# Cross attention and the joints of a two-layer transformer kernel, ordered by token tiles

**Trace summary.** How to read it: one execution, slowest core, us unless ns; L and a number is a source line. 1 busy time by engine, 2 the same in 40 slices (tenths; PEclk the granted TensorE clock), 3 DMA queues, 4 the chain that set the end, 5 groups by cost and what they waited for, 6 DMA issues and landing times.

```text
span 661.0 us, 10864 instructions; the slowest of 8 cores (655.7 to 661.0 us)
## 1 busy us (share of the span) xinstructions
PE 577.7 (87%) x4206; PEld 476.8 (72%) x4206; DVE 424.8 (64%) x794; ACT 326.1 (49%) x587; POOL 38.4 (6%) x52
## 2 busy tenths in 40 slices
PE   2989999999988889999999999989799881777774
PEld 2979999998777679999999888868598541222221
DVE  2669667897577497988888754476552349633433
ACT  4687542385567586665655643476234521211112
POOL 1000000000000000000000000000000004233220
PEclk9989999999989989999999999979989996555555
DMA  8944656425345137978866678548838985999995
GB/s 253 305 136 136 193 181 198 137 65 183 120 124 186 58 128 227 299 280 284 278 233 192 191 230 305 165 132 264 261 132 292 291 287 161 329 344 340 338 347 184
DMA packets 36127, 145.26 MB, mean 220 GB/s; under 512 B 3944, under 2 KB 5224, under 8 KB 31852
## 3 DMA queue, kind: packets, MB, share of 16 engines
q1 hardware_dynamic: 28224, 102.94, 48.8%
q0 software_dynamic: 4752, 33.56, 14.9%
q10 hardware_dynamic: 3100, 8.07, 3.8%
HBM read 144.41 MB, written 1.19 MB: 220 GB/s over the span
## 4 chain that ended last, share of the span: by engine, by line
PE 68%; DMA 14%; DVE 10%; ACT 4%; issue 3%; SPq 0%; DVEq 0%; ACTq 0%; POOLq 0%
PE ring L687 11%; PE ring L690 11%; PE ring L691 11%; DMA sb_experts<-experts,sb_area 10%; PE acc L687 6%; PE acc L691 5%; PE acc L690 5%; DMA sb_raw<-wstream 4%; PE acc L874 3%; PE ring L1429 1%; PE ring L1061 1%; PE ring L722 1%; DVE sb_halves L2010 1%; PE acc L1409 1%; PE ring L1000 1%
## 5 line engine op out<-in xcount | busy, mean ns | idle before, releaser
L1494 ACT ACTIVATE sb_halves<-sb_raw 128x1024 fp32r<-128x1024 f32 x132 | 137.1, 1059 | 110.3 <-PE ring L687 57.7
L2010 DVE TENSOR_TENSOR sb_halves<-sb_raw,sb_halves 128x1024 fp32r<-128x1024 f32 x132 | 157.5, 1223 | 47.4 <-ACT sb_halves L1494 45.7
L687 PE MATMUL ring<-sb_XH,sb_halves 128*128 128x256 f32 x552 | 158.4, 287 | 3.5 <-DVE sb_halves L2010 3.4
L690 PE MATMUL ring<-sb_XL,sb_halves 128*128 128x256 f32 x552 | 156.9, 284 | 0.0
L691 PE MATMUL ring<-sb_XH,sb_halves 128*128 128x256 f32 x552 | 156.8, 284 | 0.0
L687 PEld LDWEIGHTS ring<-sb_XH,sb_halves 128*128 128x128 f32 x552 | 106.5, 193 | 6.7 <-issue 6.3
L691 PEld LDWEIGHTS ring<-sb_XH,sb_halves 128*128 128x128 f32 x552 | 106.6, 193 | 0.0
L690 PEld LDWEIGHTS ring<-sb_XL,sb_halves 128*128 128x128 f32 x552 | 106.5, 193 | 0.0
L1409 PE MATMUL acc<-sb_xrows,sb_row_hot 64*128 64x512 f32 x64 | 38.6, 705 | 36.3 <-DVE sb_area L2598 32.2
L2598 DVE SCALAR_TENSOR_TENSOR sb_area<-sb_experts,acc 128x1024 f32<-128x1024 f32 x28 | 34.1, 1221 | 43.4 <-DMA sb_experts<-experts,sb_area 40.2
L1409 PEld LDWEIGHTS acc<-sb_xrows,sb_row_hot 64*128 64x128 f32 x64 | 16.1, 309 | 62.5 <-DVE sb_area L2598 42.0
(11 more groups left out here) (411 smaller groups left out, 980.9 us busy)
## 6 DMA issues: line engine op xcount, KB each, us to landing
sb_raw<-wstream SPq DMA_DIRECT2D x132, 512.0 KB, 5.4
sb_area<-wstream SPq DMA_DIRECT2D x46, 512.0 KB, 7.2
sb_whole<-wstream SPq DMA_DIRECT2D x14, 512.0 KB, 6.9
sb_area<-gains ACTq DMA_DIRECT2D x3, 512.0 KB, 6.5
sb_area<-consts SPq DMA_DIRECT2D x1, 1510.0 KB, 21.0
sb_area<-mem ACTq DMA_DIRECT2D x1, 1024.0 KB, 15.5
relvec<-relrow ACTq DMA_DIRECT2D x1, 1024.0 KB
sb_keys<-keys ACTq DMA_DIRECT2D x1, 1024.0 KB, 11.6
```

What stands on the lines that cost most here:

```text
L687: ins = mm(out, w[0], x[0], start=first, stop=False)
L690: mm(out, w[0], x[1], start=False, stop=False)
L1494: A(hi[:, r, :], raw[:, r, :], ACT.Copy).then_inc(S("hi_ready"), 1)
L2010: tt(lo[:, r, :], raw[:, r, :], hi[:, r, :].bitcast(F32), ALU.subtract).then_inc(S("lo_ready"), 1)
```

**Timings so far.**

| what | value |
|---|---|
| median of 3 timed runs | 663.9 us (662.88, 663.90, 664.05) |
| span of the profiled execution, slowest core | 661.0 us |
| spans of the 8 cores | 655.7 to 661.0 us |
| TensorE matmul busy | 577.7 us, 87% |
| VectorE busy | 424.8 us, 64% |
| ScalarE busy | 326.1 us, 49% |
| TensorE's share of the chain that ended last | 68% |

**Reference program.**

```python
def rmsnorm(x, gain):
    x32 = x.astype(jnp.float32)
    y = x32 * lax.rsqrt(jnp.mean(x32 * x32, axis=-1, keepdims=True) + RMS_EPS)
    return (y * gain.astype(jnp.float32)).astype(x.dtype)

# CROSS_HEADS = 4, CROSS_HEAD_DIM = 128, D_FF = 2816
def memory_cross_attention(xn, memn, wq, wk, wv, wo):
    b, s, _ = xn.shape
    m = memn.shape[1]
    q = (xn @ wq).reshape(b, s, CROSS_HEADS, CROSS_HEAD_DIM)
    k = (memn @ wk).reshape(b, m, CROSS_HEADS, CROSS_HEAD_DIM)
    v = (memn @ wv).reshape(b, m, CROSS_HEADS, CROSS_HEAD_DIM)
    logits = jnp.einsum('bshd,bmhd->bhsm', q, k).astype(jnp.float32) * (CROSS_HEAD_DIM ** -0.5)
    p = jax.nn.softmax(logits, axis=-1)
    o = jnp.einsum('bhsm,bmhd->bshd', p, v.astype(jnp.float32)).astype(xn.dtype).reshape(b, s, CROSS_WIDTH)
    return o @ wo

def conv_glu_ffn(xn, w_up, conv_w, conv_b, w_down):
    gu = xn @ w_up
    gate, up = jnp.split(gu, 2, axis=-1)
    gate = causal_dwconv(gate, conv_w) + conv_b.astype(gate.dtype)
    return (jax.nn.silu(gate) * up) @ w_down

# first layer (then a second one: hybrid_mixer and an expert layer)
    x = x + rmsnorm(token_mixer(rmsnorm(x, norm_mix_pre), ...), norm_mix_post)
    h = memory_cross_attention(rmsnorm(x, norm_cross_pre), rmsnorm(mem, mem_norm), w_cq, w_ck, w_cv, w_co)
    x = x + rmsnorm(h, norm_cross_post)
    h = conv_glu_ffn(rmsnorm(x, norm_ffn_pre), w_ffn_in, ffn_conv_w, ffn_conv_b, w_ffn_out)
    x = x + rmsnorm(h, norm_ffn_post)
```

**Modification.** The cross query is computed by token rows: 128 tokens by 512 query columns for one tile at a time (`query_rows`), copied to SBUF by ScalarE, transposed by TensorE and copied to `cqT` by VectorE; the pieces of `w_cq` are laid out by pairs of rows for it, so that all four are needed by each tile. Tile 0's part stands ahead of tile 1's transposes in TensorE's order. The first slots at the two other joints (`proj_tile`) are multiplied tile by tile, 128 columns each, tile 0 ahead of tile 1's transposes. XH and XL of tile 0 are made between the two tiles of the joint. The exponents of the cross attention read the score bank directly, with the root as their scale, and the order of its units, banks and hooks is written out anew.

```diff
-            def proj_unscaled(key, k, X=X2):
-
-                banks = [acc[:, 0, j, 0:T] for j in range(2)]
-                pe.wait_ge(S("xnh_ready"), 8 + 2 * (k - 1))
+            def proj_tile(key, k, t, X=X2):
+
+                tok = slice(t * P, (t + 1) * P)
                 for j in range(2):
+                    out = acc[:, 0, j, tok]
                     q, r = piece(key, j)
                     for c in range(KC):
-                        if j == 0:
+                        if j == 0 and t:
                             pe.wait_ge(S("xh_chunk"), 8 * (k - 2) + c + 1)
+                        elif j == 0 and c % 4 == 0:
+                            pe.wait_ge(S("xnh_ready"), 8 + 2 * (k - 2) + c // 4 + 1)
                         wh, wl = part(r, lambda z: z[:, c * P:(c + 1) * P])
-                        ins = mm(banks[j], wh, X[0][:, c, :], start=c == 0, stop=False)
-                        if c == 0 and j == 0 and q > 0:
+                        ins = mm(out, wh, X[0][:, c, tok], start=c == 0, stop=False)
+                        if c == 0 and j == t:
                             ins.then_inc(S("piece_free"), 1)
-                        mm(banks[j], wl, X[0][:, c, :], start=False, stop=False)
-                for j in range(2):
-                    q, r = piece(key, j)
+                        mm(out, wl, X[0][:, c, tok], start=False, stop=False)
                     for c in range(KC):
                         if j == 0 and c % 4 == 0:
-                            pe.wait_ge(S("xT_ready"), 4 * k + 3 + c // 4)
+                            pe.wait_ge(S("xT_ready"), 4 * k + 2 * t + c // 4 + 1)
                         wh, _ = part(r, lambda z: z[:, c * P:(c + 1) * P])
-                        ins = mm(banks[j], wh, X[1][:, c, :], start=False, stop=c == KC - 1)
-                        if c == 0 and j == 1:
-                            ins.then_inc(S("piece_free"), 1)
-                    ins.then_inc(S("first_done"), 1)
+                        ins = mm(out, wh, X[1][:, c, tok], start=False, stop=c == KC - 1)
+                    if t:
+                        ins.then_inc(S("first_done"), 1)
...
+            def query_rows(t, first, last):
+
+                if t == 0 and first == 0:
+                    pe.wait_ge(S("acc_free"), 1)
+                for k in range(first, last):
+                    pe.wait_ge(S("xT_ready"), 8 + 2 * t + k // 2 + 1)
+                    wide(lambda _: acc[:, 0, t, :], ("cq", 0), k, lambda ins, _: ins.then_inc(S("first_done"), 1),
+                         int(k > 0), [t])
+
+            def query_T(t):
+
+                pe.wait_ge(S("first_copied2"), t + 1)
+                tile_to_T(("qT", t), crows, t)
+
+            U1 = len(ATT1)
+            query_rows(0, 0, 3)
             tile_T(2, 1)
-            proj_unscaled(("cq", 0), 2)
-
-            def first_scores():
-
-                pe.wait_ge(S("first_copied2"), 2)
-                score(len(ATT1))
-
-            proj_T(("cq", 1), ("cq", 1), X2, first_scores)
-            pe.wait_ge(S("cq_copied"), 1)
-            attention(ATT2, len(ATT1))
-
-            def cross_out_T():
-
-                pe.wait_ge(S("att_out"), len(ATT1) + len(ATT2))
-                tile_to_T(("coT", 1), oc, 1)
+            query_rows(0, 3, 4)
+            query_rows(1, 0, 2)
+            query_T(0)
+            query_rows(1, 2, 4)
+            score(U1, True)
+            score(U1 + 1)
+            query_T(1)
+            turn(U1)
+            score(U1 + 2)
+            turn(U1 + 1)
+            pv(U1)
+            score(U1 + 3)
+            pv(U1 + 1)
+            turn(U1 + 2)
+
+            def cross_out_T(t):
+
+                pe.wait_ge(S("att_out"), U1 + 2 * t + 2)
+                tile_to_T(("coT", t), oc, t)
+
+            cross_out_T(0)
+            turn(U1 + 3)
 
             def crossed(t, c):
 
@@ -1183,10 +1221,12 @@
                     pe.wait_ge(S("coT_ready"), t + 1)
 
             proj_acc(2, [("co", i) for i in range(2)], X2, crossed,
-                     {(0, 2): lambda: pv(len(ATT1) + len(ATT2) - 1), (0, 3): cross_out_T, (1, 3): lambda: tile_T(3, 0)})
-
+                     {(0, 1): lambda: pv(U1 + 2), (0, 2): lambda: pv(U1 + 3), (0, 3): lambda: cross_out_T(1),
+                      (1, 3): lambda: tile_T(3, 0)})
...
+            proj_tile(("up", 0), 3, 0)
             tile_T(3, 1)
-            proj_unscaled(("up", 0), 3)
+            proj_tile(("up", 0), 3, 1)
...
+            proj_tile(("fk", 0), 4, 0)
             tile_T(4, 1)
...
-            proj_unscaled(("fk", 0), 4)
+            proj_tile(("fk", 0), 4, 1)
...
+            def query_copy(t):
+
+                act.wait_ge(S("first_done"), t + 1)
+                link(A(crows[:, t, :], acc[:, 0, t, :], ACT.Copy), "first_copied2")
+
+            def tile_XH(k, t, g, X):
+
+                for h in range(2):
+                    b = got(act, ("xn", k, t, h))
+                    for i in range(4):
+                        c = 4 * h + i
+                        ins = A(X[:, c, t * P:(t + 1) * P], b[:, i * P:(i + 1) * P], ACT.Copy, scale=C(g, c))
+                        if t:
+                            ins.then_inc(S("xh_chunk"), 1)
+                    if t == 0:
+                        ins.then_inc(S("xnh_ready"), 1)
+
+            def joint_first(use, key, g):
 
                 acc_root(use, 0)
                 feed(key)
+                tile_XH(use + 1, 0, g, XH)
                 acc_root(use, 1)
...
+                if kind == "cross":
+                    b = got(act, ("score", u))
+                    for k in range(2):
+                        ins = A(attP[:, u % 2, k * n:(k + 1) * n], b[:, k * n:(k + 1) * n], ACT.Exp, scale=rstd_q[:, t:t + 1],
+                                bias=amx[:, u % 4, k:k + 1], accum_out=asum[:, u % 4, k:k + 1])
+                    link(ins, "att_exp")
+                    return
...
-            tile_XH(2, "g_cross", XH)
+            joint_first(1, ("mix", 3), "g_cross")
+            feed(("cq", 0))
+            tile_XH(2, 1, "g_cross", XH)
             load_gain(1, gain)
-            feed(("cq", 0))
-            for t in range(NT):
-                x_root(2, t)
-            for j in range(2):
-                first_copy(2, j, cqT[:, j, :])
+            x_root(2, 0)
+            query_copy(0)
+            x_root(2, 1)
             feed(("cq", 1))
-            attention(ATT2, len(ATT1))
+            query_copy(1)
+            U1 = len(ATT1)
+            exponents(U1)
+            exponents(U1 + 1)
+            take(("co", 1), 0)
+            turned_weights(U1)
+            exponents(U1 + 2)
+            turned_weights(U1 + 1)
             take(("co", 1), 1)
+            exponents(U1 + 3)
+            turned_weights(U1 + 2)
+            turned_tile(("coT", 0), 0, 0)
+            turned_weights(U1 + 3)
             turned_tile(("coT", 1), 0, 1)
             root_ready()
-            joint_roots(2, ("co", 1))
-            tile_XH(3, "g_ffn", XH)
+            joint_first(2, ("co", 1), "g_ffn")
+            tile_XH(3, 1, "g_ffn", XH)
...
-                    remainder(2 * SLOT_AT[key] + 2 + t, (2 * SLOT_AT[key] + 2 + t) % NR)
+                    q = 2 * SLOT_AT[key] + 2
+                    if t == 0:
+                        remainder(q, q % NR)
+                        tile_XL(use + 1, 0, g, (XH, XL))
+                        remainder(q + 1, (q + 1) % NR)
 
             def scaled_scores(u):
 
                 kind, t, heads, n = UNITS[u]
                 m = len(heads)
                 b = got(dve, ("score", u))[:, 0:m * n].rearrange("p (h s) -> p h s", h=m)
+                if kind == "cross":
+                    link(V.tensor_reduce(amx[:, u % 4, 0:m], b, AX.X, ALU.max, negate=True))
+                    link(ts(amx[:, u % 4, 0:m], amx[:, u % 4, 0:m], rstd_q[:, t:t + 1], None, ALU.mult), "att_max")
+                    return
...
+            def query_turned(t):
+
+                b = got(dve, ("qT", t)).rearrange("p (h t) -> p h t", h=4)
+                link(V.tensor_copy(cqT[:, :, t * P:(t + 1) * P], b), "cq_copied")
...
-            tile_XL(2, "g_cross", (XH, XL))
+            joint(1, ("mix", 3), "g_cross")
             feed(("cq", 0))
+            tile_XL(2, 1, "g_cross", (XH, XL))
             x_inverse()
             link(ts(rstd_q, rstd_x, P ** -0.5, None, ALU.mult))
-            attention(ATT2, len(ATT1))
+            query_turned(0)
+            feed(("cq", 1))
+            U1 = len(ATT1)
+            scaled_scores(U1)
+            scaled_scores(U1 + 1)
+            query_turned(1)
+            take(("co", 1), 0)
+            scaled_scores(U1 + 2)
+            weighted(U1)
+            scaled_scores(U1 + 3)
+            weighted(U1 + 1)
+            rest_tile(("coT", 0), 0, 0, "coT_ready")
+            take(("co", 1), 1)
+            weighted(U1 + 2)
+            weighted(U1 + 3)
             rest_tile(("coT", 1), 0, 1, "coT_ready")
-            joint(2, ("co", 1))
-            tile_XL(3, "g_ffn", (XH, XL))
```

(88 more changed lines are left out.)

27 lines of the change are left out of this document (1 added, 26 removed).

**After the run.** New time over old: 1.0137, so slower.

The changed kernel takes 672.7 us (median of 4 runs: 671.39, 671.64, 673.77 and 695.69) against 663.65 us of the kernel before (4 runs, 662.88 to 664.05). The ratio, without the run of 695.69 us, is 1.0137, with a 95% interval from 1.0102 to 1.0172. On the chips of the experiments whole dies often ran at a lower granted clock, how many of them differed from kernel to kernel, and the kernel before was among those with the most (690 to 696 us in nearly all its runs), so the medians there can't be set against each other, and the experiments are compared by cores whose mean granted TensorE clock was above 0.89, by their spans and by distances between landmarks in their traces.

The account below looks back on a forecast made before the run. The prediction took TensorE's fixed order, with 2.8 us waits for x, to bound the joints and a chain over the engines to bound cross attention. It summed 2 us lost and 4 gained to 662.0 us, range 657.5 to 677.5.

Parts of the forecast that it names:

- the chain behind the scores gets shorter by 3 to 5 us: Cross attention: with the scaling pass gone, the chain over the engines after the scores shortens by 3 to 5 us.
- the scaling pass that disappears: Cross attention: the change removes the scaling pass, counted toward a chain 3 to 5 us shorter; no separate size given.
- the scores start about where they did, since the third weight piece comes only after tile 1's joint: Cross attention: tile 0's query is ready with tile 1's, so the start of the scores hardly moves; no size given.
- tile 1 of x comes some 2.5 us later, while TensorE has work: Joints: VectorE does tile 0's remainders (2.3 us) first, in the cross joint also a weight piece (1.23 us), delaying tile 1.
- a matmul of 128 columns costs a weight load, 0.12 us, and so 5.7 us more per slot: First slots at the two other joints: 96 matmuls of 128 columns take 11.5 instead of 5.8 us.
- The rival of 0.21 us per matmul: Two first slots: 128-column matmuls take about 0.21 us, each slot loses about 10 us, 677 us; only slower overall given, 0.36.
- each of the two first slots loses 1 us, 2 us together: First slots at the two joints outside cross attention: each put at 1 us lost after the wait absorbs added products.
- the wait and the slow restart behind it take in 4 to 5 us: First slots: the 2.8 us wait for x and the slow restart absorb some 4 to 5 of 5.7 us added.

**Why the prediction was wrong.**

The forecast was 662.0 us, 2 us faster; the kernel became 9 us slower, to 672.7 us, inside the stated range (657.5 to 677.5 us) but on the other side. The upper end of the range stood for matmuls of 128 columns 0.21 us apart, which did not come at the full clock, so that the time lies inside it is luck.

**The main cause.** Two things. The cross attention takes 49.5 instead of 44.8 us between its two joints on the slowest core, and the feed-forward joint takes 2.0 us more on every core and, on half of the cores, another 3 to 5 us because TensorE's granted clock falls to half behind the slot for 6.8 or 10.2 us; on the slowest core the feed-forward part is 6.9 us longer (201.9 against 194.9 us). Each part was also run without the other: with the cross attention alone changed the longest core (of those with a mean granted clock above 0.89) took 664.8 us, with the tile slots alone 666.1 us, against 661.0 us before: 3.8 and 5.1 us. In the mean of such cores it is 2.6 and 4.4 us, 7.0 of the 9.2 us of the whole change; the other 2 us lie behind the feed-forward part, in a stage that was 1.9 and 0.6 us shorter than before in these two kernels and 0.5 us longer with the whole change, and their cause is not known. With the whole change and only the feed-forward joint put back, the longest such core fell from 671.8 to 665.2 us.

**That the chain behind the scores gets shorter by 3 to 5 us: this step failed.** It grew by 3 us: from the later of the two first scores to the output product 12.35 us before, 15.4 us after (from the joint's first transposes to the output product 33.3 and 37.0 us). The forecast counted the scaling pass that disappears, and not the overlap that disappears with it. Before, the first unit's scores stood between the two halves of the last query product, and its exponents ran at 207.46 to 208.56 us while TensorE multiplied; ScalarE's table for the exponent, 1.28 us, was loaded beside it as well, ahead of ScalarE's wait for VectorE's maximum:

```profile
204.65 1.28 ACT L1538 ACT_TABLE_LOAD   x1
...
207.46 0.51 ACT L1538 ACTIVATE sb_area<-sb_area,sb_small 128x256 f32<-128x256 f32 x1 [1.52 <-DVE sb_small L2052]
```

After, the product is finished before any score, and these rows of ScalarE in the changed kernel's timeline

```profile
210.43 1.28 ACT L1581 ACT_TABLE_LOAD   x1 [1.29 <-DVE sb_small L2098]
211.72 0.56 ACT L1581 ACTIVATE sb_area<-ring,sb_small 128x256 f32<-128x256 f32 x1
...
214.19 1.06 ACT L1535 ACTIVATE sb_halves<-sb_raw 128x1024 fp32r<-128x1024 f32 x1
215.16 0.58 ACT L1599 ACTIVATE sb_area<-ring 128x512 f32<-128x512 f32 x1
```

lie on the path: the table load, then the exponents of two units one after the other, then a weight piece ahead of the first turned weights. TensorE stands for 2.40 us for the exponents. The table load is on the path though there was room for it: ScalarE stood idle for 1.29 us right ahead of it, on all eight cores, until the maximum was there, and only then loaded the table. In the code the exponents now wait for two things ahead of the first activation, the maximum and the score bank, where they waited for the maximum alone; that this moved the load behind the wait is likely and was not run. All this is read from the rows of both traces; no run took the table load or the order of ScalarE alone. Another 1.0 us (12.5 instead of 11.5 us) lies between the output product's start and the next joint, and the forecast had nothing for it.

**That the scores start about where they did, since the third weight piece comes only after tile 1's joint: right only for the second unit, and a price was not seen.** The wait was named, and the scores, now all behind the product, started 21.6 us behind the joint's first transposes, where before the second unit's started at 21.0 us but the first unit's at 16.35 us. But the third quarter also stands ahead of tile 1's transposes: TensorE waited for it for 2.92 us and the transposes came 12.0 us behind tile 0's. With only two quarters ahead they came after 8.1 us, the cross part shrank from 49.5 to 46.7 us, and the mean span of the cores with a granted clock above 0.89 from 667.1 to 665.0 us.

**That tile 1 of x comes some 2.5 us later, while TensorE has work: right.** With the order of ScalarE and VectorE alone changed, the wait at a joint grew from 2.8 to 5.5 us; in the changed kernel tile 0's products cover it, at the two other joints wholly.

**That a matmul of 128 columns costs a weight load, 0.12 us, and so 5.7 us more per slot: right to within 0.7 us.** They start 0.112 us apart, against 0.12 us for 256 columns, so 96 of them take 10.8 us against 5.8 us of the 48 wide ones, an estimate of 5.0 us more. The Trainium skill, in TensorE: Matmul & The Clock Gate, section LDWEIGHTS (loading the stationary operand), puts a weight load at its columns divided by 1.2 in ns, 107 ns for 128 columns; the trace agrees with 0.11 us. The rival of 0.21 us per matmul appeared in the trace only at the halved clock, where a matmul of 256 columns takes the same 0.21 us.

**That each of the two first slots loses 1 us, 2 us together: mis-sized.** The feed-forward one cost 2.0 us on the cores that kept their clock (197.1 against 195.1 us) and 5.1 to 6.8 us on the others; the last joint cost little (231.1 us in the mean from its first transposes to the end, 230.6 us before). Two terms were wrong. The forecast let the wait and the slow restart behind it take in 4 to 5 us, so 1.2 to 2.2 us for the restart. But before, one core of eight had no slow restart at this joint, and its feed-forward part took 194.9 us, where the other seven, at half clock for some 3.4 us, took 194.9 to 195.4 us: the restart was worth 0.5 us at most. Of the 5.0 us more of products 3.0 us were taken in, and 2.0 us remained. And the clock behind the slot is what the sum left out. It took the half clock for something that a wait causes, and that goes when the wait is filled. In the changed kernel the wait was filled, and on one core the clock fell from full (2.4 GHz) to half (1.2 GHz) at about 249 us with TensorE recorded busy for 2.50 us of the 3 us up to 249.0 us, no wait of it longer than 0.50 us, and came back at about 259 us; the metric is the slowest of eight cores, so it counts although four cores of eight escape. The Trainium skill, in TensorE: Matmul & The Clock Gate, section HAM oscillation — how this bites in real kernels, ties a renewed fall of the clock to TensorE's waits for data. The traces agree with it where there is such a wait: before, the clock fell behind the 2.8 us wait on seven of eight cores, and in the variant with half of each first slot by tiles a 2.7 us wait came back and all eight cores halved. It doesn't by itself explain this core, nor why the stretch is 6.8 or 10.2 us long instead of 3.4 us.

**What stays open.** What tips a core into the long stretch at half clock, of 6.8 us or more. It came on 4 of 8 cores of the whole change, on 7 of 8 with two quarters of the query ahead of tile 1's transposes instead of three, on 7 of 10 cores above 0.89 with the tile slots alone, on 8 of 8 with half of each first slot by tiles, and on none of 18 such cores with the old feed-forward joint (8 before, 6 with that joint alone put back, 4 with the cross part alone). Of the 22 other cores with the old joint, whose mean clock was lower because of other stretches, two had one of 6.8 us and none one of 10.2 us. So the tile order of this joint makes it longer and far more frequent, and isn't its only source; the same slot at the joint into the second layer shows none, at a granted clock of 1.00 throughout on all eight cores. Open too is whether the order at the joints has a part in the clock of whole dies: on the chip where the kernel before took 694.5 us in the median, the kernel with two quarters ahead took 670.5 us, with every core of its four runs at 0.900 to 0.912.

**What to carry to other kernels.**

Filling a wait with work is worth the wait only if what fills it needs nothing that is made behind that wait: here the third quarter needed a weight remainder that VectorE makes after tile 1's x, and what waited for the transposes waited for it too. Splitting a product by tiles doubles its weight loads, and work put between two steps on VectorE delays the second by its own length: count both against the wait (here some 5.0 and 2.7 us against 2.8 us and a restart worth 0.5 us at most). Where all scores are taken after the product, the first exponents have nothing left to hide behind. And look where a table load stands in the trace: here 1.28 us of it moved behind a wait that it could have run beside.

**What the runs showed of the hardware.**

A matmul of 128 moving columns in fp32r, each with new weights, started 0.11 us after the one ahead of it, hardly sooner than one of 256 columns (0.12 us), while 512 columns took 0.23 us; so up to 256 columns a narrower product saves next to nothing. The granted clock can fall to half while the records show TensorE at work without a wait of more than half a microsecond, on some cores of one execution and not on others, and it stayed down for 6.8 or 10.2 us, at a cost of 3.1 or 4.7 us. A stretch of 3.4 us at half clock behind a wait cost 0.5 us at most. On ScalarE a table load of 1.28 us began right behind the work ahead of it in the kernel before, and only behind a wait of 1.29 us in the changed one, on the eight cores of each.
